# Reading the paged cache by two queues, four pages a step, in a fused decoder-layer kernel

### What is the reference?

```python
PAST_LEN = 2048; PAGE_SIZE = 128; MOBA_BLOCK = 256; MOBA_TOPK = 3
kmean = mean(cache_k[pt_full].reshape(bd, n_full, MOBA_BLOCK, h, dh), axis=2)
gate = einsum('bshd,bnhd->bshn', q, kmean)
_, sel = top_k(gate, 3)
s_sel, s_own = q @ cache_k[selected pages], q @ k_own
p = softmax(concat([s_sel, s_own]) * scale)
out = p_sel @ cache_v[selected pages] + p_own @ v_own
...
h = x + concat([rwkv_out, attention_out]) @ w_out
idx, g = product_key_top16(rms_norm(h) @ w_pq)            # 8 heads x 16 experts a token
act = gelu(einsum('cd,chkd->chk', x, expert_u[idx]))
y = h + einsum('chk,chkd->cd', g * act, expert_v[idx])
```

### Which lines change?

Transfers: each unit is loaded at once; the even pages still by SyncE, the odd ones (j = 1, 3) by GpSimd as indirect transfers, with row numbers that VectorE works out at the start (page number times 128 plus the partition). GpSimd starts all odd pages of all 64 units ahead of its first gather. Its ten mask products for the first 128 tokens go to VectorE.

TensorE: a unit is taken whole. Keys: four matmuls of 512 columns in place of eight of 256. Values: four of 512 columns, one a page, in the four 32-column groups, in place of sixteen of 128 columns with 2 stationary columns; each group holds one page's part, and each sample's output is copied by ScalarE and turned and summed over the groups by four small matmuls (OT). The samples' q, k, v projections are spread over four column groups and summed by one more matmul (qks).

The orders of all three lists are made anew: the samples' softmax stands ahead of the first norm, all value units end before the routing's last job, and attention units 3 to 5 move behind the first gather.

```diff
+POOL_UNITS = 64
...
+        def on_pool(n, j):
+            return n < POOL_UNITS and j % 2 == 1
...
+        def page_free(eng, n):
+            if n in (1, 2):
+                filled(eng, last_use({1: 11, 2: 12}[n]))
+            elif n > 2:
+                eng.wait_ge(cache_used, n - 2)
...
+            def load_pages(n):
+
+                page_free(sp, n)
+                b, g = unit_of(n)
+                for j in range(4):
+                    if on_pool(n, j):
+                        continue
                     k = sp.value_load(pg[0:1, b * NPAGE + 4 * g + j:b * NPAGE + 4 * g + j + 1], min_val=0, max_val=N_POOL - 1)
                     sp.dma_start(page(n, j), A["cache_k" if n < 32 else "cache_v"][bass.ds(k, 1)].rearrange("a p n -> p (a n)"))\
-                        .then_inc(cache_in[2 * (n % 3) + j // 2], 16)
+                        .then_inc(even_in[n % 3], 16)
...
+                if t == 2:
+                    for hf in range(2):
+                        load = QKV_LOAD + 2 * part + hf
+                        w_arrived(pe, load)
+                        for c in range(KC):
+                            q = 32 * (c % 4)
+                            i = mm(b[q:q + 32, hf * 256:(hf + 1) * 256], xT[:, c, T - 32:T], wslot[W_SLOT[load]][:, c, :],
+                                   start=c < 4, stop=c >= 4, skip_group_check=True)
...
+            def j_qks(job, part):
+                end(job, mm(b[0:NB, :], const[:, o:o + NB], tmpY[:, :], start=True, stop=True))
...
+            def cache_unit(n):
+                pe.wait_ge(even_in[n % 3], pages_due(n, False))
+                if n < POOL_UNITS:
+                    pe.wait_ge(odd_in[n % 3], pages_due(n, True))
                 if n < 32:
-                    rhs = page(n, 2 * hf, 2).rearrange("p (a c t) -> p a c t", a=2, c=4)
+                    rhs = page(n, 0, 4).rearrange("p (a c t) -> p a c t", a=4, c=4)
                     for c in range(4):
-                        i = mm(pS[32 * c:32 * c + 32, o:o + 256], Qz[:, c, b, :], rhs[:, :, c, :],
-                               start=(b == 0 and hf == 0), stop=b == NB - 1, skip_group_check=True)
+                        i = mm(pS[32 * c:32 * c + 32, o:o + 512], Qz[:, c, b, :], rhs[:, :, c, :],
+                               start=b == 0, stop=b == NB - 1, skip_group_check=True)
                 else:
-                    for j in (2 * hf, 2 * hf + 1):
-                        for c in range(4):
-                            i = mm(pS[32 * c:32 * c + 2, o:o + P], PTs[:, 4 * g + j, 16 * c + 2 * b:16 * c + 2 * b + 2],
-                                   page(n, j)[:, c * P:(c + 1) * P], start=(g == 0 and j == 0), stop=False,
-                                   skip_group_check=True)
+                    o, heads = 1024 + (b % 2) * 512, slice(32 * (b // 4), 32 * (b // 4) + 32)
+                    for j in range(4):
+                        i = mm(pS[32 * j:32 * j + 32, o:o + 512],
+                               PTs[:, 4 * g + j, heads], page(n, j),
+                               start=g == 0, stop=g == 3 and j > 0, skip_group_check=True)
...
         @block.gpsimd
-            pool.wait_ge(const_in, 16)
-            masks(0)
+            pool.wait_ge(rows_ready, 1)
+            for n in range(POOL_UNITS):
+                page_free(pool, n)
+                b, g = unit_of(n)
+                for j in range(4):
+                    if on_pool(n, j):
+                        k = b * NPAGE + 4 * g + j
+                        tg.indirect_dma_start(page(n, j), None, A["cache_k" if n < 32 else "cache_v"].rearrange("a p n -> (a p) n"),
+                                              bass.IndirectOffsetOnAxis(ap=page_rows[:, k:k + 1], axis=0))\
+                            .then_inc(odd_in[n % 3], 16)
             for kind, t, n in gathers:
...
+            def page_indices():
+                dve.wait_ge(page_in, 16)
+                L(tv.tensor_copy(actv[:, :], pg[:, :]))
+                L(ts_(actv[:, :], actv[:, :], float(PAGE), C("row", 1), ALU.mult, ALU.add))
+                tv.tensor_copy(page_rows, actv[:, :]).then_inc(rows_ready, 1)
```

More of the change, by code:

```diff
@@ L38 @@
 for _n, _w in (("rope", 2 * 16), ("rope_s", 16), ("iota16", 16), ("lower8", 64), ("scan", SEQ),
-               ("own8", NB), ("eps", 1), ("dup64", DH), ("four32", 32)):
+               ("own8", NB), ("eps", 1), ("row", 1), ("dup64", DH), ("four32", 32)):
     C_OFF[_n] = _o
@@ L81, in constants @@
     put("eps", np.full((P, 1), NORM_EPS))
+    put("row", i)
     put("dup64", i % DH == np.arange(DH)[None])
@@ L158 @@
[L158 to L187, removed]
@@ new lines @@
+    ("S", 0), ("aexp", 0), ("qkv", 0, 1), ("nat", 0, 0), ("nat", 0, 1), ("nat", 0, 2), ("nat", 0, 3), ("A", 0, 0, 0),
+    ("A", 0, 0, 1), ("A", 0, 0, 2), ("A", 0, 1, 0), ("A", 0, 1, 1), ("A", 0, 1, 2), ("qks", 1), ("qkv", 2, 2),
+    ("qkv", 1, 1), ("G", 0), ("qks", 2), ("PT", 0), ("qkv", 2, 1), ("PV", 0), ("S", 1), ("qkT", 2, 0), ("qkT", 2, 1),
+    ("P", 0, 1, 0), ("aexp", 1), ("P", 0, 1, 1), ("XP", 0, 1, 0), ("XPT", 0, 1, 0), ("XP", 0, 1, 1), ("XPT", 0, 1, 1),
+    ("cache", 0), ("cache", 1), ("cache", 2), ("P", 0, 2, 0), ("P", 0, 2, 1), ("PT", 1), ("XP", 0, 2, 0),
@@ new lines @@
+    ("cache", 3), ("XPT", 0, 2, 0), ("XP", 0, 2, 1), ("cache", 4), ("XPT", 0, 2, 1), ("P", 0, 3, 0), ("cache", 5),
+    ("P", 0, 3, 1), ("XP", 0, 3, 0), ("cache", 6), ("XPT", 0, 3, 0), ("XP", 0, 3, 1), ("cache", 7), ("XPT", 0, 3, 1),
+    ("cache", 8), ("P", 0, 4, 0), ("P", 0, 4, 1), ("cache", 9), ("XP", 0, 4, 0), ("XPT", 0, 4, 0), ("cache", 10),
+    ("XP", 0, 4, 1), ("XPT", 0, 4, 1), ("cache", 11), ("P", 0, 5, 0), ("P", 0, 5, 1), ("cache", 12), ("XP", 0, 5, 0),
+    ("cache", 13), ("XPT", 0, 5, 0), ("XP", 0, 5, 1), ("cache", 14), ("XPT", 0, 5, 1), ("cache", 15), ("U0", 0),
@@ new lines @@
+    ("PV", 1), ("cache", 16), ("own",), ("TZ", 0, 0), ("cache", 17), ("TZ", 0, 1), ("A", 0, 0, 3), ("cache", 18),
+    ("A", 0, 0, 4), ("cache", 19), ("A", 0, 1, 3), ("cache", 20), ("A", 0, 1, 4), ("U", 0), ("cache", 21), ("ys", 0),
+    ("dS", 0), ("cache", 22), ("qkT", 1, 0), ("qkT", 1, 1), ("cache", 23), ("U", 1), ("ys", 1), ("cache", 24),
+    ("dS", 1), ("cache", 25), ("yi", 0, 0), ("cache", 26), ("yi", 0, 1), ("cache", 27), ("mean", 0), ("cache", 28),
+    ("var", 0), ("cache", 29), ("cache", 30), ("cache", 31), ("S", 2), ("h", 0, 0), ("h", 0, 1), ("sexp",),
@@ new lines @@
+    ("aexp", 2), ("hrms", 0), ("PTs", 0), ("PTs", 1), ("PTs", 2), ("PTs", 3), ("poD",), ("xfT", 0, 0), ("xfT", 0, 1),
+    ("PT", 2), ("cache", 32), ("cache", 33), ("cache", 34), ("qT", 0, 0), ("cache", 35), ("qT", 0, 1), ("cache", 36),
+    ("OT", 0), ("cache", 37), ("sc", 0, 0), ("qT", 0, 2), ("qT", 0, 3), ("cache", 38), ("sc", 0, 1), ("cache", 39),
+    ("cache", 40), ("OT", 1), ("qT", 0, 4), ("qT", 0, 5), ("PV", 2), ("sc", 0, 2), ("cache", 41), ("qT", 0, 6),
+    ("cache", 42), ("cache", 43), ("cache", 44), ("OT", 2), ("qT", 0, 7), ("cache", 45), ("sc", 0, 3), ("cache", 46),
@@ new lines @@
+    ("nat", 1, 0), ("nat", 1, 1), ("cache", 47), ("nat", 1, 2), ("nat", 1, 3), ("cache", 48), ("OT", 3), ("S", 3),
+    ("cache", 49), ("cache", 50), ("cache", 51), ("cache", 52), ("OT", 4), ("cache", 53), ("cache", 54),
+    ("cache", 55), ("cache", 56), ("OT", 5), ("cache", 57), ("cache", 58), ("gexp", 0), ("cache", 59), ("cache", 60),
[16 rows of a table added]
+    ("xfT", 2, 0), ("xfT", 2, 1), ("xfT", 1, 0), ("xfT", 1, 1), ("v", 0, 19), ("hrms", 2), ("hrms", 1), ("qT", 1, 0),
[11 rows of a table added]
+    ("v", 1, 31), ("gelu", 0, 7), ("gexp", 1), ("yrms", 1, 0), ("gelu", 1, 0), ("gelu", 1, 1), ("gelu", 1, 2),
@@ new lines @@
+    (0, "level_mask", 0, 2, 0), (0, "level_mask", 0, 2, 1), (0, "qkT_copy", 2, 0), (0, "qkT_copy", 2, 1),
+    (0, "att_b", 1), (0, "level_add", 0, 1, 0, "XP"), (0, "queries_spread"), (0, "level_add", 0, 1, 0, "XPT"),
+    (0, "level_add", 0, 1, 1, "XP"), (0, "level_add", 0, 1, 1, "XPT"), (0, "level_mask", 0, 3, 0),
+    (0, "level_mask", 0, 3, 1), (0, "level_add", 0, 2, 0, "XP"), (0, "level_add", 0, 2, 0, "XPT"),
+    (0, "level_add", 0, 2, 1, "XP"), (0, "level_add", 0, 2, 1, "XPT"), (0, "level_mask", 0, 4, 0),
@@ new lines @@
+    (0, "level_mask", 0, 4, 1), (0, "level_add", 0, 3, 0, "XP"), (0, "level_add", 0, 3, 0, "XPT"),
+    (0, "level_add", 0, 3, 1, "XP"), (0, "level_add", 0, 3, 1, "XPT"), (0, "level_mask", 0, 5, 0),
+    (0, "level_mask", 0, 5, 1), (0, "level_add", 0, 4, 0, "XP"), (0, "level_add", 0, 4, 0, "XPT"),
+    (0, "level_add", 0, 4, 1, "XP"), (0, "level_add", 0, 4, 1, "XPT"), (0, "level_add", 0, 5, 0, "XP"),
+    (0, "level_add", 0, 5, 0, "XPT"), (0, "level_add", 0, 5, 1, "XP"), (0, "level_add", 0, 5, 1, "XPT"),
@@ new lines @@
+    (0, "xfT_copy", 0, 1), (0, "x_copy", 0), (0, "sample_output", 0), (0, "rank_halves", 0, 0),
+    (0, "rank_halves", 0, 1), (0, "sample_output", 1), (0, "att_c", 2), (0, "rank_halves", 0, 2),
+    (0, "sample_output", 2), (0, "rank_halves", 0, 3), (0, "sums", 0), (0, "sample_output", 3),
```

(166 more changed lines are left out.)

172 lines of the change are left out of this document (56 added, 116 removed), and 58 rows, old and new, of tables (ORDER, STEPS).

### What did one profiled run look like?

One profiled execution on the slowest core, in us unless ns is written; L12 is line 12 of the kernel. 1 busy time (PEld: TensorE's weight loads), 2 busy tenths in 40 slices (PEclk: granted clock), 3 DMA queues, 4 the chain that ended last, 5 costly groups with the idle time before them and its releaser, 6 DMA issues.

```text
span 1242.7 us, 16600 instructions
## 1 busy us (share of the span) xinstructions
PE 790.4 (64%) x5936; PEld 480.6 (39%) x5936; DVE 715.8 (58%) x1624; ACT 116.3 (9%) x228; POOL 525.5 (42%) x542
## 2 busy tenths in 40 slices
PE   5999988887886453787788783345033333333874
PEld 4857865565863221365654670112011001100311
DVE  2274422142748468878784459776968786545411
ACT  3131111110211000011110010001000000000001
POOL 0000011000000235277655327777767777777553
PEclk9999899888997565779988886578555566665588
DMA  8520267777937899999999979999999999999976
GB/s 323 176 70 22 74 221 235 232 236 233 391 116 229 266 399 401 371 410 408 409 374 379 383 269 362 409 378 396 410 409 383 409 364 392 409 410 409 371 289 253
DMA packets 121971, 393.83 MB, mean 317 GB/s; under 512 B 14450, under 2 KB 14579, under 8 KB 116899
## 3 DMA queue, kind: packets, MB, share of 16 engines
q0 software_dynamic: 76032, 276.86, 56.9%
q1 hardware_dynamic: 45858, 115.93, 27.2%
HBM read 389.32 MB, written 3.41 MB: 316 GB/s over the span
## 4 chain that ended last, share of the span: by engine, by line
PE 31%; POOL 21%; DMA 20%; issue 10%; SPq 10%; DVE 7%; ACT 1%; POOLq 0%; DVEq 0%
POOL ring L1261 21%; DMA ring<-in_expert_v,idx 10%; PE pR L717 8%; SPq L583 5%; PE pS L820 5%; SPq L584 5%; PE pR L709 4%; PE pR L1041 4%; DVE ring L1761 3%; DMA ring<-in_expert_u,idx 3%; PE pR L1070 2%; DMA cache<-in_w_pq 2%; DMA amr<-in_state_wkv 1%; PE pS L792 1%; DMA ring<-in_w_pq 1%
## 5 line engine op out<-in xcount | busy, mean ns | idle before, releaser
L1261 POOL DMA_INDIRECT ring<-in_expert_u,idx x256 | 247.9, 968 | 383.8 <-DVEq L1670 213.5
L1761 DVE CUSTOM_DVE_ANT_0 ring<-ring,pS 128x1024 f32<-128x1024 f32 x256 | 305.0, 1219 | 117.3 <-DMA ring<-in_expert_u,idx 112.4
L820 PE MATMUL pS<-ring,hx 128*32 128x512 f32 x1024 | 191.5, 877 | 248.7 <-DMA ring<-in_expert_v,idx 247.7
L1261 POOL DMA_INDIRECT ring<-in_expert_v,idx x256 | 249.8, 976 | 113.7 <-issue 74.1
L820 PEld LDWEIGHTS pS<-ring,hx 128*32 128x32 f32 x1024 | 39.7, 139 | 365.6 <-issue 363.4
L1240 POOL TENSOR_TENSOR amr<-amr,const 128x512 f32<-128x512 f32 x10 | 12.6, 1268 | 196.3 <-DVEq L1426 133.6
L717 PE MATMUL pR<-ring,xT 128*128 128x256 f32 (+1 forms) x288 | 65.0, 387 | 1.8 <-DVE hx L1339 1.8
L799 PE MATMUL pS<-ring,hx 128*2 128x128 f32 x672 | 35.0, 353 | 32.4 <-DMA ring<-in_cache_v 32.2
L717 PEld LDWEIGHTS pR<-ring,xT 128*128 128x128 f32 (+1 forms) x288 | 45.7, 161 | 19.9 <-DVE hx L1339 2.2
L709 PE MATMUL pR<-xT,ring 128*128 128x264 f32 x224 | 52.1, 397 | 1.0 <-DVE xT L1297 1.0
L1449 DVE TENSOR_TENSOR amr<-amr,pR 128x512 f32<-128x512 f32 x40 | 26.2, 684 | 45.3 <-PE pR L905 45.1
(11 more groups left out here) (308 smaller groups left out, 1180.0 us busy)
## 6 DMA issues: line engine op xcount, KB each, us to landing
ring<-in_cache_k SPq DMA_DIRECT2D x84, 256.0 KB, 2.9
ring<-in_cache_v SPq DMA_DIRECT2D x84, 256.0 KB, 6.0
ring<-in_w_in SPq DMA_DIRECT2D x13, 1024.0 KB, 4.9
cache<-in_cache_k SPq DMA_DIRECT2D x44, 256.0 KB, 3.1
cache<-in_cache_v SPq DMA_DIRECT2D x44, 256.0 KB, 6.3
ring<-in_w_pq SPq DMA_DIRECT2D x8, 1024.0 KB, 10.6
ring<-in_w_out SPq DMA_DIRECT2D x4, 1024.0 KB, 6.0
ring<-in_expert_u,idx POOLq DMA_INDIRECT x256, 7.8
```

The source lines that it names most:

```text
L820: i = mm(pS[32 * j:32 * j + 32, 1024 + hf * 512:1536 + hf * 512], wT(t, k // 4)[:, k % 4, j, :], row[:, hf * 512:(hf + 1) * 512], start=k ...
L1261: tg.indirect_dma_start(ring[:, s, :], None, A["expert_u"] if kind in ("u", "su") else A["expert_v"], bass.IndirectOffsetOnAxis(ap=ids[:, ...
L1761: tv.tensor_tensor_reduce(out=row, in0=row, in1=pS[:, 0:D_MODEL], scale=1.0, scalar=0.0, op0=ALU.mult, op1=ALU.add, accum_out=actv[:, n:n ...
```

### What were the times without the change?

| what | before |
|---|---|
| median of 3 runs | 1240.72 us (1236.02 to 1243.39) |
| profiled execution, its time | 1244.55 us |
| its span | 1242.7 us |
| TensorE busy | 790.4 us (64%), 5936 matmuls |
| VectorE busy | 715.8 us (58%) |
| ScalarE busy | 116.3 us (9%) |
| GpSimd busy | 525.5 us (42%) |
| moved by DMA | 393.83 MB, mean 317 GB/s |

### What happened to the run time?

The edit saved 3.9% of the run time.

The changed kernel takes 1192.73 us (median of 4, 1188.48 to 1194.28) against 1240.51 us: the ratio is 0.9612, with a 95% interval of 0.9574 to 0.9651, faster by 3.9%. The profiled execution has a span of 1190.6 us, 52.1 us under the 1242.7 us of before; the execution profiled before took 1244.55 us, 4 us more than the median of its kernel, so the two profiles differ by more than the 47.8 us between the medians.

A forecast was written before the change was run, and what follows sets the result against it. It took SyncE's page issuing to bound the kernel before the first expert row and the DMA engines behind it. From 1241 us it took 37 us before and 31 us behind: about 1172 us, 8 in 10 between 1125 and 1218.

The forecast's parts named there:

- The limit and its price: Before the first expert row: SyncE's own issuing of 256 cache pages sets the pace, about 1.12 us a page.
- The next limit: Cache stage, once SyncE's issuing no longer limits: the DMA engines, at about 300 GB/s (234/0.78).
- The pages' pace: Cache stage: the 67 MB of cache pages take 224 us in place of 287.
- Through the first gather 37 us: Ahead of the expert rows: VectorE's first product comes at about 410 us, from 447.66, counted as 37 us.
- a longer sum: TensorE's work on values, keys and samples' projections: 64 us less, of which 37 us were counted because VectorE's chains stay.
- the price of the wide matmuls: Value matmuls on TensorE: 128 of 512 columns at 187 ns each, 24 us in place of 53.
- The samples' three projections: TensorE's projections in the chain of waits, about 7 us each: shrink by some 14 us together.
- 31 us behind the first gather: Expert-row part: about 48 pages, 12.6 MB, no longer share the engines with gathers; at 405 GB/s, 31 us saved.
- Slower, by a first gather 50 us later: GpSimd's gathers wait behind its last odd page: first gather about 497 us, time about 1260 us; slower had chance 0.06.

### Why was the prediction right, and where it missed?

**The main cause.** The gain of 47.8 us comes from letting two engines start the cache's pages, in work lists laid for that pace. With all pages back on SyncE and everything else of the change kept the kernel took 1267.2 us, 74 us above the 1192.7 us of the change and 25 us above the kernel before. With the odd pages given to GpSimd in the old work lists it took 1230.9 us, only 12 us less than before. In the key phase SyncE started a 256 KB page every 1.11 us in the kernel before, and every 1.10 us with the wide matmuls and the new lists. Reading half of each page in the kernel before made it slower (1271.0 us) with the DMA engines at 0.36 busy, so bytes were not the limit. The Trainium skill's page "DMA: Bandwidth & Descriptors" says under "SWDGE vs HWDGE vs iDMA" that transfers started by SyncE and by GpSimd run on the same 16 DMA engines, and that starting them on several engines saves only the time of the starting. The trace agrees: at a DMA share of 0.78 the second starter raised 234 GB/s to 310 (200 to 300 us), and where the share is 1.0 (900 to 1000 us) the rate stayed at 401 to 402.

**The limit and its price: right.** The prediction named SyncE's issuing as the limit of the stage, 1.12 us a page. It measured 1.11 us.

**The next limit: wrong.** The prediction took the DMA engines for the next limit, at about 300 GB/s (234 divided by their share of 0.78). The changed kernel moved 310 and 317 GB/s at shares of 0.87 and 0.89, so they were not full. SyncE now waited for TensorE to free page buffers, 73.4 us in 150 to 450 us (31.6 at the keys, 41.8 at the values), while TensorE was busy for 88 of 100 us. This points to TensorE's work list as the next limit; no run took work out of it to see. The pages' pace came out near the forecast all the same, 242 us for the last 252 pages or 0.96 us a page against 0.88 (224 us for 256); that is in part luck.

**Through the first gather 37 us: right in size, wrong in make-up.** GpSimd's first gather of an expert row, behind which the second part of the kernel begins, moved from 422.9 to 386.0 us, 36.9 us. The forecast spoke of VectorE's first product with such a row, from 447.66 to about 410 us. That was a misreading: the first product stands at 437.64 us (395.97 us after), and the one at 447.6 us is the second, behind the samples' state (413.34 us after, 34.2 us earlier). The 37 us were counted out of a longer sum in which TensorE was to lose 64 us of work. The step that failed there is the price of the wide matmuls, "128 of 512 columns at the 187 ns": the trace holds two records for every float32 matmul here (1,024 for 512 value matmuls written, 256 for 128), so 256 records at 187 ns are 48 us, not 24. Measured, the value matmuls went from 52.6 us (35.0 + 17.6) to 45.9 (29.5 + 16.4) and the keys from 43.4 to 35.6, about 14 us together where about 50 were forecast. Even these are not due to the width: with the matmuls cut back to 256 and 128 columns and two queues kept they took 45.3 and 34.9 us, and the kernel 1192.4 us, no change. TensorE's whole busy time fell from 790.4 to 767.7 us where 64 were to go, and with all pages on SyncE and the wide matmuls it was 790.4 us again. That the first gather moved by just 37 us was therefore luck.

The samples' three projections, forecast to shrink by 14 us, did so by 11: from 20.9 us to 6.7, and 3.1 for the matmuls that sum the four column groups. The page "TensorEngine Tiling (Array Packing)" of the Trainium skill says under "Key Properties" that different tiles of the array can load and multiply in parallel. The trace agrees: 96 records of about 380 ns each, before and after, fill 20.9 us in one column group and 6.7 us in four. The kernel before, then the changed one:

```profile
L717 PE MATMUL pR<-ring,xT 128*8 128x256 f32 x96 | 20.9, 379 | 1.8 <-DVE hx L1339 1.8
```

```profile
L731 PE MATMUL pR<-ring,xT 128*32 128x256 f32 x96 | 6.7, 382 | 0.0
```

**The queue and the orders: a part the prediction did not see.** It priced the orders as a mere place for the pages. Measured, the split is worth 12 us in the old orders (1230.9 us, odd pages of 50 units on GpSimd and its masks kept there) and 74 us in the new ones, and the new orders without the split cost 25 us (1267.3 us with narrow matmuls). In the old orders SyncE could still start 58 pages behind the first gather. With the split put into them, GpSimd waited 10.0 us for the routing at the first gather, and TensorE waited 20.9 us for masks that stood in GpSimd's queue behind pages without a free buffer. The new orders move the masks to VectorE and three attention units behind the gather, so pages and routing meet at 386 us. Which of these moves counts most was not tried.

**31 us behind the first gather: half came.** It was 15.2 us (819.8 to 804.6), of which some 4 us may be that the execution profiled before lay above its median. The bytes did leave: 378 GB/s over 819.8 us are 309.9 MB, 366 GB/s over 804.6 us are 294.5 MB. But the engines' share fell with them from 0.97 to 0.94, most of it at the start. The first 215 us behind the gather, in the kernel before and in the changed one:

```profile
422.90:638.00 215.10, 139.88 (x1376) 90.62 (x1372) 161.06 (x281) 15.57 (x28) 121.51 (x127) 0.77 1.01 394
```

```profile
386.00:601.00 215.00, 116.61 (x806) 72.09 (x806) 162.74 (x293) 19.84 (x38) 130.71 (x137) 0.69 0.90 345
```

With no cache pages beside them GpSimd started 137 gathers in this stretch in place of 127, 5 MB more, where some 15 MB of pages had made room. The rest stayed empty: 49 GB/s less over 215 us are 10.5 MB that were not carried. The step that failed took bytes moved away for time saved at full rate, though the gather stream stalls on buffers. Two other kernels say that bytes are not time here. With half of each page's bytes left out, 302 MB were moved behind the first gather and it took 827.4 us, longer than the 819.8 before; with the split in the old orders, where 50 pages still came behind the gather, it took 806.2 us, nearly as short as with none. How much of the 15.2 us the missing pages brought is therefore open. Placing the first steps of the samples' state update later, which broke up a stall of 16.4 us in the gathers, changed nothing, 1194.5 us: the next wait, for TensorE to free the first value rows, ended at 467.7 us in place of 468.6. What holds that wait was not tried, nor the samples' projections in column groups by themselves.

**Slower, by a first gather 50 us later: did not happen.** The new orders with one queue come out in that way, though through SyncE and not through GpSimd: the first gather is 29.6 us later, at 452.5 us, and the kernel takes 1267.2 us.
